# Multiplying zeros on TensorE during the serial chains of a two-layer encoder trunk

## The chip, the cores and the metric

The program runs on one core of a Trainium2 chip. The metric is the device time of one execution in microseconds (us). A core has five engines that run their own instruction streams and meet at semaphores: TensorE (PE, matrix multiplies, which it writes into the eight banks of PSUM), VectorE (DVE), ScalarE (ACT), GpSimd (POOL) and SyncE (SP, which issues most DMAs here). TensorE's clock has two levels, 1.2 and 2.4 GHz; the profile calls them a granted clock of 0.50 and 1.00.

## The reference

Input x is 256 tokens by 1024 channels in float32, with 256 memory tokens beside it. There are two layers of three sub-layers, each wrapped as x + RMSNorm(f(RMSNorm(x))):

```python
for layer in range(DEPTH):                                   # DEPTH = 2
    h = rms_norm(x, mix_pre_g[layer])
    y = hybrid_mixer(h, w_in[layer], ...)                    # MLA, GQA and differential attention,
    x = x + rms_norm(y, mix_post_g[layer])                   #   each projected, gated, summed, projected
    h = rms_norm(x, mem_pre_g[layer])
    m = rms_norm(mem, mem_norm_g[layer])
    y = memory_cross_attention(h, m, mem_wq[layer], mem_wkv[layer], mem_wo[layer])
    x = x + rms_norm(y, mem_post_g[layer])
    h = rms_norm(x, ffn_pre_g[layer])
    if layer % 2 == 0:
        y = swiglu(h, dense_w_gate[i], dense_w_up[i], dense_w_down[i])     # F = 2816
    else:
        y = moe_swiglu(h, moe_w_router[i], moe_b_router[i], ...)           # top 2 of 8 experts
    x = x + rms_norm(y, ffn_post_g[layer])
```

Every matmul works at float32 precision, and all weights (some 420 MB with the eight experts) are read once from HBM.

## The kernel before

**Tiling.** The 256 tokens are two tiles of 128 (NT = 2). A dense product takes transposed activations (8 chunks of 128 channels by 256 tokens) as the stationary operand and streams weights 512, 480 or 384 columns wide. Float32 precision is made of three fast products: both operands are split into a high and a low part, and `three` (lines 1513 to 1517) multiplies high by high, high by low and low by high.

**Weights.** SP loads raw weights into six slots; ACT copies a unit's high part (`w_hi`, L275), DVE subtracts to get the low part (`w_lo`, L280), and PE's `unit` waits for the low part. ACT may run four units ahead; it is released by PE (`s_used`).

**Activations.** After each norm, PE transposes the tokens into channels. `gained_T` (L1710) does it a token tile at a time by 16 transposes of 128x128 (L1582), each bank of four copied by ACT (high part, L622) and DVE (low part, L991); `split_ready` (L1571) makes PE wait until all four banks are copied before the matmuls that use them. `plain_T` (L1588, transposes L1595) is the form without a split, for attention operands and branch outputs.

**Order on PE.** PE's stream is written out by hand, once per layer, and runs strictly in the order of the program: the combined input projection, the three attentions with gate and branch projections filled in between, `w_out`, the memory attention, and the channel mixer. Between stages PE waits for chains on the other engines. They are of these kinds: (a) a post-norm, in which ACT sums squares, POOL makes the reciprocal root (L424 to L429) and DVE scales and adds (L1107), before `gained_T`; (b) the copies behind `gained_T`; (c) the scaling of the differential attention's rows (L1377) and the copies of its transposes (L1143), before the gate matmuls; (d) in layer 1, the router: 32 narrow matmuls (L1842), a DVE chain that finds the top two experts (L1431 to L1438), ten small instructions for the ranks in an expert (L1849 to L1853), and then the rows' way to DRAM by indirect DMAs and back into `S1`, which `gather` waits for (`s_xe`, L1861; transposes L1864).

**Experts.** Eight experts, each in eleven steps of 256 hidden columns, in pairs in a loop; each has at most 128 rows a round.

**PSUM.** Banks 0 and 1 hold scores, 2 and 3 transposes and attention outputs, 4 to 7 the accumulators. In the channel mixers banks 0 to 3 hold the outputs.

**Zeros.** The tile `zeros` (128 x 512, float32) is there already: POOL clears it at the start and uses it to clear DRAM buffers.

Of the kernel before, what the change touches and what calls it, by code (L numbers as in the profile page):

```python
# [8 lines left out]
P = 128  # L9
# [53 lines left out]
def run(work, units=None):  # L63

    for _ in islice(work, units):
        pass
# [32 lines left out]
def build(nc, A):  # L99
# [16 lines left out]
    with ctx:  # L116
        def sb(name, shape, dt=f32):
            return ctx.enter_context(nc.sbuf_tensor(name, shape, dt))

        def sem(name):  # L120
            return ctx.enter_context(nc.semaphore(name))
# [25 lines left out]
        zeros = sb("zeros", [P, 512])  # L147
# [11 lines left out]
        ps = ctx.enter_context(nc.psum_tensor("ps", [P, 8, 512], f32))  # L159
# [50 lines left out]
        s_sq1 = sem("second_tile_squares_summed")  # L210
        s_y0 = sem("dense_outputs_gained")
        s_pool = sem("pool_chain")
        s_rstd = sem("rstd_ready")
        s_rows = sem("rows_ready")
        s_acc = sem("acc_ready")
# [179 lines left out]
        def _(pool):  # L395
# [16 lines left out]
            def step(ins):  # L412
                chain[0] += 1
                ins.then_inc(s_pool, 1)
                pool.wait_ge(s_pool, chain[0])
# [97 lines left out]
            def expert_rows():  # L513
# [49 lines left out]
                for c in range(2):  # L563
                    for t in range(NT):
                        nc.gpsimd.indirect_dma_start(  # L565
                            out=ZU[:, t, D * c:D * c + D], out_offset=None, in_=yg_dram,
                            in_offset=bass.IndirectOffsetOnAxis(ap=idx[:, 2 * c + t:2 * c + t + 1], axis=0)).then_inc(s_back, 16)

            step(nc.gpsimd.memset(mhalf[:, :], -0.5))
            step(nc.gpsimd.memset(zeros[:, :], 0.0))  # L570
            pool.wait_ge(s_raw[0], 32)
            load_gain(1)
            mem_rows()
# [935 lines left out]
        def _(pe):  # L1509
            T = nc.tensor  # L1510
# [21 lines left out]
            def tok(t):  # L1532
                return lambda src, k: src[:, k, P * t:P * t + P]

            def claim(n):

                if c.acc + n > 4:
                    pe.wait_ge(s_acc_free, c.acc + n - 4)
# [28 lines left out]
            def blocks(n, w, nks, act):  # L1567
                for b in range(n):
                    yield from block(w, nks, act)

            def split_ready():  # L1571

                pe.wait_ge(s_acc_free, c.acc)
# [14 lines left out]
            def plain_T(cols, heads, width):  # L1588

                for h in range(0, heads, 2):  # L1590
                    if c.pt >= 2:
                        pe.wait_ge(s_pt_copied, c.pt - 1)
                    for n in range(2 * min(2, heads - h)):
                        hh, t = h + n // 2, n % 2
                        ins = T.transpose(ps[0:width, 2 + c.pt % 2, P * n:P * n + P], cols(t, hh), ident[:, :])  # L1595
                    ins.then_inc(s_pt, 1)
                    c.pt += 1
# [60 lines left out]
            def branch_outputs_T():  # L1658

                plain_T(lambda t, k: ZU[:, t, P * k:P * k + P], BW // P, P)  # L1660
                c.branches += 1
# [40 lines left out]
            def ffn_end(step0, u0, it0, nt, y0):  # L1702
                hid_T(step0, NSTEP - 1, 0, it0, nt)
                down(u0 + FFN_UNITS - 2, it0, step0, NSTEP - 1, nt, y0, False, True)

            def rows_ready():
                c.rows += 1
                pe.wait_ge(s_rows, c.rows)

            def gained_T(src):  # L1710

                split_T_by_tile(src, lambda t: pe.wait_ge(s_norm, NT * c.pre + t + 1))
                c.pre += 1

            pe.wait_ge(s_ident, 16)
            for L in range(DEPTH):
                gained_T(ZU)
                split_ready()
                run(blocks(3, W1C, (2, 2, 2, 2), (hT_hi, hT_lo)))

# [70 lines left out]
                attention(16, diff_scores, diff_values, DV, gated(), 12, diff=True)  # L1791
                gates = gated()
                run(gates, 4)
                rows_ready()
                branch_outputs_T()
                run(gates)

                merged = c.acc
                split_T_by_tile(S1, lambda t: pe.wait_ge(s_acc_free, merged - 2 + 2 * t))
                split_ready()  # L1800
# [1 line left out]

                pe.wait_ge(s_kmem, 16 * (L + 1))
                plain_T(lambda t, h: ZU[:, t, 1024 + P * h:1024 + P * h + P], 8, P)
                gained_T(ZU)
                split_ready()
                run(blocks(2, 512, (2, 2, 2, 2), (hT_hi, hT_lo)))
                for half in range(2):
# [15 lines left out]
                split_ready()  # L1824
                run(blocks(2, 512, (2, 2, 2, 2), (hT_hi, hT_lo)))

                gained_T(ZU)
                split_ready()
                if L == 0:
                    for half in range(2):  # L1830
                        gate_up(FFN0[0] + 2 * half, 0, 0, 0, 0, NT, (hT_hi, hT_lo), half)
                    ffn_steps(0, FFN0[0], 0, NT, (hT_hi, hT_lo), 0)
                    ffn_end(0, FFN0[0], 0, NT, 0)
                    c.done = LAYER0[1]

            pe.wait_ge(s_wrl, 1)
# [6 lines left out]
                                       wr_split[:, k, :], start=k == 0 and m == 0, stop=k == 7 and m == 1)  # L1843
            ins.then_inc(s_acc, 1)

            pe.wait_ge(s_tri, 32)
            rows_ready()
            bk = acc_bank(c.acc + 1)
# [3 lines left out]
            T.matmul(ps[:, bk, 2 * NE:3 * NE], ones, MASK[:, 0, :], start=True, stop=False)  # L1852
            T.matmul(ps[:, bk, 2 * NE:3 * NE], ones, MASK[:, 1, :], start=False, stop=True).then_inc(s_acc, 1)  # L1853

            pe.wait_ge(s_rounds, 1)
            nr = pe.value_load(rounds[0:1, 0:1], min_val=1, max_val=2)

# [98 lines left out]
```

## Time and profile before

| | |
|---|---|
| time, median of 3 runs | 1991.36 us (1988.13 to 1992.2) |
| profiled execution: time | 1991.51 us |
| profiled execution: span from the first to the last instruction | 1989.9 us |
| mean granted TensorE clock over the span | 0.962 |
| PE busy | 1810.0 us, 91% of the span |
| DVE busy | 1360.6 us, 68% |
| ACT busy | 1102.2 us, 55% |
| POOL busy | 174.5 us, 9% |
| DMA, mean | 237 GB/s, 471.59 MB |

The time of an execution lies 1.6 us above its span. Times of instructions are counted from the start of the span. The end of a matmul is modelled: a 512-column matmul is shown 0.39 us long while the next one starts 0.23 us after it, so that the cost of a matmul in a row of them is read from the distance of the starts.

### The profile page before, as it was taken

The numbers are of one execution on the slowest core, as the hardware profiler recorded it, in microseconds if no ns is written. First come the engines' busy times: TensorE is split into PE (matmuls) and PEld (weight loads), VectorE is DVE, ScalarE is ACT, GpSimd is POOL, SyncE is SP. The second block draws the span as 40 slices with busy tenths as digits, with TensorE's granted clock in tenths as the row PEclk, the third lists the DMA queues.
The fourth block names the chain that finished last, engine by engine and source line by source line (L and its number), as shares of the span: only waits on it lengthen the run. The fifth ranks groups of instructions, "written<-read, shape, count | busy, mean of one in ns | idle before, by whom it ended". The sixth has DMA issues, their size and how long they took to land. (4 is left out here: it accounts for less than half of the span.)

```text
span 1989.9 us, 25763 instructions
## 1 busy us (share of the span) xinstructions
PE 1810.0 (91%) x8238; PEld 1448.6 (73%) x8238; DVE 1360.6 (68%) x1693; ACT 1102.2 (55%) x1628; POOL 174.5 (9%) x211
## 2 busy tenths in 40 slices
PE   7899998887999789999888759999999999999993
PEld 6687776676888668787676647777777777777773
DVE  5554575655555575456555548898988888888884
ACT  4445353444444444445435347777777777777773
POOL 2160003001000106200201010000000000000001
PEclk9999999898999999999898869999999999999997
DMA  9447534334555454844333259999999999999992
GB/s 334 152 139 279 173 98 153 100 121 166 173 187 185 145 168 141 308 141 143 127 127 127 69 180 361 366 364 360 362 362 365 363 361 362 364 362 361 358 363 110
DMA packets 309781, 471.59 MB, mean 237 GB/s; under 512 B 15664, under 2 KB 226480, under 8 KB 309712
## 3 DMA queue, kind: packets, MB, share of 16 engines
q1 hardware_dynamic: 296560, 422.84, 62.6%
q0 software_dynamic: 13008, 47.78, 6.9%
q8 instruction: 42, 0.69, 0.1%
q14 instruction: 27, 0.22, 0.0%
q10 hardware_dynamic: 144, 0.07, 0.0%
HBM read 442.31 MB, written 28.31 MB: 237 GB/s over the span
## 5 line engine op out<-in xcount | busy, mean ns | idle before, releaser
L280 DVE TENSOR_TENSOR w_lo<-raw,w_hi 128x1024 fp32r<-128x1024 f32 (+2 forms) x806 | 954.5, 1224 | 267.7 <-ACT w_hi L275 260.0
L275 ACT ACTIVATE w_hi<-raw 128x1024 fp32r<-128x1024 f32 (+2 forms) x806 | 805.8, 1048 | 281.5 <-PE ps L1517 276.0
L1515 PE MATMUL ps<-w_hi,oT_hi 128*128 128x512 f32 (+1 forms) x968 | 397.8, 411 | 27.9 <-DVE oT_lo L1462 9.8
L1517 PE MATMUL ps<-w_hi,oT_lo 128*128 128x512 f32 (+1 forms) x968 | 382.0, 395 | 0.0
L1516 PE MATMUL ps<-w_lo,oT_hi 128*128 128x512 f32 (+1 forms) x968 | 380.9, 393 | 0.0
L1515 PE MATMUL ps<-w_hi,hT_hi 128*128 128x512 f32 (+1 forms) x752 | 304.0, 404 | 29.5 <-DVE hT_lo L991 8.8
L1517 PE MATMUL ps<-w_hi,hT_lo 128*128 128x512 f32 (+1 forms) x752 | 297.4, 396 | 0.0
L1516 PE MATMUL ps<-w_lo,hT_hi 128*128 128x512 f32 (+1 forms) x752 | 297.4, 395 | 0.0
L1515 PEld LDWEIGHTS ps<-w_hi,oT_hi 128*128 128x128 f32 x968 | 184.8, 191 | 81.6 <-issue 16.5
L1517 PEld LDWEIGHTS ps<-w_hi,oT_lo 128*128 128x128 f32 x968 | 184.3, 190 | 41.0
L1516 PEld LDWEIGHTS ps<-w_lo,oT_hi 128*128 128x128 f32 x968 | 185.4, 191 | 32.5
L1515 PEld LDWEIGHTS ps<-w_hi,hT_hi 128*128 128x128 f32 x752 | 144.5, 192 | 72.1 <-issue 11.2
L1515 PE MATMUL ps<-w_hi,hidT_hi 128*128 128x512 f32 x440 | 181.7, 413 | 3.6 <-DVE hidT_lo L1250 3.6
L1516 PE MATMUL ps<-w_lo,hidT_hi 128*128 128x512 f32 x440 | 172.9, 393 | 0.0
L1517 PE MATMUL ps<-w_hi,hidT_lo 128*128 128x512 f32 x440 | 171.9, 391 | 0.0
L1517 PEld LDWEIGHTS ps<-w_hi,hT_lo 128*128 128x128 f32 x752 | 144.6, 192 | 30.5
L1516 PEld LDWEIGHTS ps<-w_lo,hT_hi 128*128 128x128 f32 x752 | 144.8, 192 | 27.9
L656 ACT ACTIVATE Pr<-ps,misc 128x256 f32<-128x256 f32 x144 | 66.9, 470 | 129.7 <-DVE misc L1154 129.7
L782 ACT ACTIVATE hidT_hi<-ps 128x256 fp32r<-128x256 f32 (+1 forms) x90 | 36.7, 408 | 180.5 <-PE ps L1668 180.2
L1515 PEld LDWEIGHTS ps<-w_hi,hidT_hi 128*128 128x128 f32 x440 | 82.4, 187 | 46.9 <-DVE w_lo L280 29.7
L1517 PEld LDWEIGHTS ps<-w_hi,hidT_lo 128*128 128x128 f32 x440 | 82.6, 188 | 18.8
L1250 DVE TENSOR_TENSOR hidT_lo<-ps,hidT_hi 128x256 fp32r<-128x256 f32 (+1 forms) x99 | 44.8, 453 | 71.7 <-ACT hidT_hi L782 69.3
(205 smaller groups left out, 1483.8 us busy)
## 6 DMA issues: line engine op xcount, KB each, us to landing
raw<-in_moe_w_gate_dram SPq DMA_DIRECT2D x176, 512.0 KB, 5.1
raw<-in_moe_w_up_dram SPq DMA_DIRECT2D x176, 512.0 KB, 6.5
raw<-in_moe_w_down_dram SPq DMA_DIRECT2D x176, 512.0 KB, 5.2
raw<-in_w_in_dram SPq DMA_DIRECT2D x72, 512.0 KB, 4.7
raw<-in_mem_wkv_dram SPq DMA_DIRECT2D x32, 512.0 KB, 5.1
raw<-in_w_branch_dram SPq DMA_DIRECT2D x24, 512.0 KB, 4.6
raw<-in_w_in_dram SPq DMA_DIRECT2D x24, 480.0 KB, 5.9
raw<-in_dense_w_gate_dram SPq DMA_DIRECT2D x22, 512.0 KB, 4.0
```

Of the source, the lines that this page charges most:

```text
L275: nc.scalar.activation(w_hi[:, hi_slot(us), 0:w], raw_of(us), ACT.Copy).then_inc(s_hi, 1)
L280: nc.vector.tensor_tensor(w_lo[:, hi_slot(us), 0:w], raw_of(us), w_hi[:, hi_slot(us), 0:w].bitcast(f32), ALU.subtract).then_inc(s_lo, 1)
L656: ins = nc.scalar.activation(Pr[:, u % 2, 256 * hh:256 * hh + 256], ps[:, u % 2, 256 * hh:256 * hh + 256], ACT.Exp, bias=nmax[:, u % 4, hh ...
L782: nc.scalar.activation(hidT_hi[:, :, 0:P * nt], ps[:, 6 + par, 0:2 * P * nt].rearrange("p (k t) -> p k t", k=2), ACT.Copy).then_inc(s_hidT ...
L1250: V.tensor_tensor(hidT_lo[:, :, 0:P * nt], ps[:, 6 + par, 0:2 * P * nt].rearrange("p (k t) -> p k t", k=2), hidT_hi[:, :, 0:P * nt].bitcas ...
L1515: T.matmul(out, a_hi, b_hi, start=start, stop=False)
L1516: T.matmul(out, a_hi, b_lo, start=False, stop=False)
L1517: return T.matmul(out, a_lo, b_hi, start=False, stop=stop)
```

## The change

A helper `turn_over(n)` issues n float32 matmuls of 512 columns with `zeros` as both operands, into PSUM bank 0 (once bank 7). Nobody reads the result. It is called with fixed counts: 8 times before the first transposes (PE first waits until POOL has cleared `zeros`, whose memset moves ahead of that of `mhalf`), and then in front of or behind the transposes between stages. Per layer there are 2 and 2 around the transposes of the differential branch, 1 ahead of the transposes of the merged rows, 1 ahead of and 1 behind the `gained_T` of the memory attention, 5 or 4 ahead of that of the channel mixer and 1 behind; behind the `gained_T` of the input projection 2 or 1. Layer 0 ends with 6, the router is followed by 3, the ranks by 15. That makes 60 calls of `T.matmul`. Nothing of the reference's work is left out or reordered.

```diff
@@ POOL
+            step(nc.gpsimd.memset(zeros[:, :], 0.0))
+            nc.gpsimd.sem_inc(s_zeros, 1)
             step(nc.gpsimd.memset(mhalf[:, :], -0.5))
-            step(nc.gpsimd.memset(zeros[:, :], 0.0))
@@ PE
+            def turn_over(n, bank=0):
+
+                for _ in range(n):
+                    T.matmul(ps[:, bank, :], zeros[:, 0:P], zeros[:, :], start=True, stop=True)
...
+            pe.wait_ge(s_zeros, 1)
+            turn_over(8)
             pe.wait_ge(s_ident, 16)
             for L in range(DEPTH):
                 gained_T(ZU)
+                turn_over(2 if L == 0 else 1)
                 split_ready()
...
                 run(gates, 4)
+                turn_over(2)
                 rows_ready()
                 branch_outputs_T()
+                turn_over(2)
                 run(gates)
 
+                turn_over(1)
                 merged = c.acc
...
                 plain_T(lambda t, h: ZU[:, t, 1024 + P * h:1024 + P * h + P], 8, P)
+                turn_over(1)
                 gained_T(ZU)
+                turn_over(1)
                 split_ready()
...
+                turn_over(5 if L == 0 else 4)
                 gained_T(ZU)
+                turn_over(1)
                 split_ready()
                 if L == 0:
...
                     ffn_end(0, FFN0[0], 0, NT, 0)
+                    turn_over(6, 7)
...
             ins.then_inc(s_acc, 1)
 
+            turn_over(3)
             pe.wait_ge(s_tri, 32)
             rows_ready()
...
+            turn_over(15)
             pe.wait_ge(s_rounds, 1)
```

On PE, at the end of layer 0's memory attention, the last matmuls of `mem_wo` stand ahead of the transposes for the channel mixer (ZU holds the gained rows). Before:

```order
L1515 MATMUL ps<-w_hi,hT_hi 128x512
L1516 MATMUL ps<-w_lo,hT_hi 128x512
L1517 MATMUL ps<-w_hi,hT_lo 128x512
L1582 MATMUL ps<-ident,ZU 128x128 x16
L1515 MATMUL ps<-w_hi,hT_hi 128x512
```

Now, at the same place (line numbers are later by 2 to 7):

```order
L1517 MATMUL ps<-w_hi,hT_hi 128x512
L1518 MATMUL ps<-w_lo,hT_hi 128x512
L1519 MATMUL ps<-w_hi,hT_lo 128x512
L1540 MATMUL ps<-zeros 128x512 x5
L1589 MATMUL ps<-ident,ZU 128x128 x16
L1540 MATMUL ps<-zeros 128x512
L1517 MATMUL ps<-w_hi,hT_hi 128x512
```

Five zero products stand in the wait for the norm and one in the wait for the copies; the order of the rest is the same.

On PE, from the router's last matmuls (wr_split) over the ranks (Z holds the masks) to the load of the number of rounds. Before:

```order
L1842 MATMUL ps<-wr_split,oT_hi 128x16
L1842 MATMUL ps<-wr_split,oT_lo 128x16
L1849 MATMUL ps<-Z 128x8
L1850 MATMUL ps<-Z 128x8
L1851 MATMUL ps<-Z 128x8
L1852 MATMUL ps<-Z 128x8
L1853 MATMUL ps<-Z 128x8
L1856 TENSOR_LOAD rounds
```

Now:

```order
L1860 MATMUL ps<-wr_split,oT_hi 128x16
L1860 MATMUL ps<-wr_split,oT_lo 128x16
L1540 MATMUL ps<-zeros 128x512 x3
L1868 MATMUL ps<-Z 128x8
L1869 MATMUL ps<-Z 128x8
L1870 MATMUL ps<-Z 128x8
L1871 MATMUL ps<-Z 128x8
L1872 MATMUL ps<-Z 128x8
L1540 MATMUL ps<-zeros 128x512 x15
L1876 TENSOR_LOAD rounds
```

Three zero products now stand ahead of the ranks and fifteen ahead of the load and of the gather behind it.

## Rows read from the trace of the kernel before

**Rows 1.** The page's sections 1 and 2: engines, and clock in 40 equal slices.
```profile
PE 1810.0 (91%) x8238; PEld 1448.6 (73%) x8238; DVE 1360.6 (68%) x1693; ACT 1102.2 (55%) x1628; POOL 174.5 (9%) x211
...
PEclk9999999898999999999898869999999999999997
```

**Rows 2.** Stretches: from:to, length, busy PE, PEld, DVE, ACT, POOL, clock, DMA.
```profile
13.70:17.10 3.40, 1.20 (x6) 1.07 (x7) 3.19 (x4) 3.40 (x4) 3.40 (x7) 1.00 1.11 365
17.10:20.50 3.40, 3.40 (x10) 2.87 (x9) 1.86 (x2) 0.51 (x2) 2.46 (x5) 0.50 1.05 393
...
326.67:331.10 4.43, 4.43 (x10) 3.47 (x11) 0.00 (x0) 0.00 (x0) 2.41 (x5) 0.50 0.98 291
...
988.34:993.30 4.96, 4.96 (x12) 3.94 (x13) 0.00 (x0) 0.00 (x0) 0.00 (x0) 0.50 0.97 341
1055.37:1061.50 6.13, 6.13 (x14) 4.80 (x15) 5.88 (x5) 4.89 (x8) 1.69 (x2) 0.50 0.52 182
1139.17:1146.20 7.03, 7.00 (x32) 6.90 (x32) 2.59 (x4) 4.47 (x6) 2.65 (x5) 0.50 0.31 94
1151.90:1168.00 16.10, 0.00 (x0) 0.00 (x0) 3.83 (x12) 3.29 (x3) 4.75 (x5) 0.50 0.65 228
1172.55:1177.60 5.05, 5.05 (x12) 3.99 (x13) 3.02 (x3) 1.45 (x2) 0.00 (x0) 0.50 0.58 191
1184.00:1957.90 773.90, 763.12 (x3350) 595.75 (x3351) 681.88 (x704) 574.98 (x710) 6.93 (x13) 1.00 1.03 355
```

**Rows 3.** PE's waits, longest first: us in total, times, longest.
```profile
PE ps L1582 <- DVE ZU L1107: 22.7, 5, 7.4
```

**Rows 4.** Timeline: start, length, engine, line; first pair at half clock, second at full.
```profile
359.12 0.63 PE L1516 MATMUL ps<-w_lo,hT_hi 128*128 128x512 f32 x1
359.55 0.63 PE L1517 MATMUL ps<-w_hi,hT_lo 128*128 128x512 f32 x1
...
395.83 0.39 PE L1516 MATMUL ps<-w_lo,hT_hi 128*128 128x512 f32 x1
396.06 0.39 PE L1517 MATMUL ps<-w_hi,hT_lo 128*128 128x512 f32 x1
```

**Rows 5.** Timeline: a plain float32 product of 256 columns, at full clock.
```profile
435.32 1.96 PE L1644 MATMUL ps<-Z,PT 128*128 128x256 f32 x8 [0.95 <-DVE S L1177]
```

**Rows 6.** Timeline of the start: in brackets the engine's idle time ahead, and its releaser.
```profile
1.17 0.52 POOL L570 MEMSET zeros<- 128x512 f32 x1
...
9.40 3.65 PE L1582 MATMUL ps<-ident,ZU 128*128 128x128 f32 x16 [9.40 <-DVE ZU L1041]
...
15.90 0.46 PE L1515 MATMUL ps<-w_hi,hT_hi 128*128 128x480 f32 x1 [2.86 <-DVE w_lo L280]
```

**Rows 7.** Timeline of PE around the differential branch's transposes, layer 0.
```profile
323.20 1.09 PE L1595 MATMUL ps<-ident,ZU 128*128 128x128 f32 x8 [2.34 <-DVE ZU L1377]
326.67 0.80 PE L1515 MATMUL ps<-w_hi,oT_hi 128*128 128x512 f32 x1 [2.38 <-DVE oT_lo L1143]
```

**Rows 8.** Timeline of PE: transposes and what follows, at full and at half clock.
```profile
354.49 1.06 PE L1582 MATMUL ps<-ident,S 128*128 128x128 f32 x8 [1.74 <-DVE S L1201]
...
358.53 0.80 PE L1515 MATMUL ps<-w_hi,hT_hi 128*128 128x512 f32 x1 [1.57 <-DVE hT_lo L991]
...
675.04 3.68 PE L1582 MATMUL ps<-ident,ZU 128*128 128x128 f32 x16 [7.43 <-DVE ZU L1107]
...
680.13 0.48 PE L1515 MATMUL ps<-w_hi,hT_hi 128*128 128x480 f32 x1 [1.41 <-DVE hT_lo L991]
```

**Rows 9.** Timeline of the router, the ranks and the gather.
```profile
1143.06 0.72 POOL L429 TENSOR_TENSOR misc<-misc 128x2 f32<-128x2 f32 x1
...
1146.21 0.36 DVE L1431 SCALAR_TENSOR_TENSOR Z<-ps,misc,brt 128x8 f32<-128x8 f32 x2 [4.34 <-PE ps L1842]
...
1149.56 0.57 PE L1849 MATMUL ps<-Z 128*128 128x8 f32 x2 [3.39 <-DVE Z L1438]
...
1168.02 1.97 PE L1864 MATMUL ps<-ident,S 128*128 128x128 f32 x8 [16.19 <-DMA S<-expert_rows]
```

More of the change, by code:

```diff
@@ L212, in build @@
         s_pool = sem("pool_chain")
+        s_zeros = sem("zeros_ready")
         s_rstd = sem("rstd_ready")
```

## The prediction, made before the changed kernel was run

> **What bounds the kernel now.** I first read the page's engines and clock. PE is busy for 91% of the span, DVE for 68% [rows 1], so time goes where PE's time goes. The clock row shows nines in most slices and dips to 8 or 6 in six of the 40 slices (the 7 in the last is behind PE's work): in short stretches PE ran at 1.2 GHz. Next I asked for the busy time of such stretches [rows 2]. In each PE works without a break and nothing else holds it (326.67 to 331.10: 4.43 us busy of 4.43, DVE and ACT idle), so the low clock costs its full price there. Each such stretch stands behind a place where PE had little to do. Then the waits: the longest of PE's are the five for the norm's last step, 22.7 us in all [rows 3], and the one of 16.19 us for the experts' rows [rows 9]. The expert loop, 773.9 us of the 1989.9, has PE busy for 763.1 at full clock [rows 2], and no zeros are added in it; what comes before it can only shift it. Since PE sets the end throughout, a microsecond gained on PE ahead of the loop is one gained at the end.
>
> **The price of one zero product.** No row has it; the nearest is the float32 product of 256 columns [rows 5]. The kernel calls four of them (two heads, two key tiles) and the trace has eight rows in 1.96 us, so a call is two instructions, about 0.22 us apart ((1.96 - 0.39) / 7, with the last one's length of about 0.39 taken off). A call at 512 columns should be two instructions of 0.43 us: 0.86 us at 2.4 GHz and, as 0.43 against 0.23 us between 512-column starts shows [rows 4], about 1.71 at 1.2 GHz. The bounds are 0.46 (two instructions at the 0.23 of the fast format) and 1.71. I take 0.86, or 1.71 where the clock is low; the sixty calls are 52 to 103 us of PE work, all to be placed in idle time.
>
> **Do they fit into the waits?** A wait's slack is its idle time plus some 0.16 us, since the shown end of the last matmul is later than the next could start (0.39 against 0.23).
> - Start: PE is idle until 9.40. The memset of zeros takes 0.52 us [rows 6] and PE can begin at about 1.9. Eight calls take 6.9 us at full and 13.7 at half clock. PE's first work before, 3.65 us of transposes, was half clock (0.22 us each, as against 0.11 in rows 8) and behind it, at 13.7, the clock was 1.00 [rows 2, 6], so I expect about 4 us at half clock: 2.5 calls, then 5.5 at 0.86, together 9.0 us, until 10.9. The transposes start 1.5 us late but take 1.9 instead of 3.65. What follows is a chain of four copies and the split of the first weights (w_lo ends the wait before 15.90). Started from transposes at full clock it takes about 5.4 us, so the first matmul comes at about 16.2: +0.3 us (bounds -0.3 and +6).
> - 2 and 2 around the differential transposes: 1.72 in 2.50 and 1.72 in 2.54 us [rows 7]: nothing.
> - 1 behind a `gained_T`: 0.86 in 1.57 [rows 8]; 1.71 would be 0.14 late.
> - 6, 5 and 4 ahead of a `gained_T`: 5.2 in 7.6 [rows 8]; the other two stand in waits of the same kind, of the 22.7 us of rows 3, and fit likewise: nothing.
> - 3 behind the router: 2.6 or 5.1 in 3.55 [rows 9]. This is the one place where a half clock costs at once: up to 1.6 us on the path.
> - 15 behind the ranks: 12.9 or 25.7 in 16.35 [rows 9]. With the clock low for 4 us first: 2.5 + 12.5 calls, 15.0 us: fits with 1.3 to spare.
> Between memset and gather nothing else is queued behind a zero product but PE's own next work, and no other engine waits for zeros. POOL's mhalf comes 0.5 us later and is first used after 13 us: nothing.
>
> **What the clock gives back.** A matmul row at half clock costs 0.43 against 0.23 us [rows 4], so a fully busy low stretch gives back 0.466 of its length. All that is counted if the zeros keep the clock at 2.4 GHz across the wait.
> - Input projection, 17.10 to 20.50 low and fully busy [rows 2]: 3.40 x 0.466, -1.5 for the slightly narrower columns. With the start, **-1.2**.
> - Gate projections of both layers: 4.43 and 4.96 us low [rows 2]: -2.1 and -2.3, **-4.4**.
> - Five of the `gained_T` ran at half clock (the five of rows 3, one is 675.04): 5.09 us from the first transpose to the first matmul [rows 8]. At full clock the same step for the merged rows took 4.04 (354.49 to 358.53). Not half is saved: behind the transposes stand four copies on ACT (0.6 us) and four on DVE (0.7 us), which PE does not speed up. -1.0 each, **-5.0**.
> - Matmuls behind `gained_T` in layer 1, 1055.37 to 1061.50 low: -2.9 in full. I count half, since in layer 0 the same place had full clock at once: **-1.4**.
> - Router: 32 matmuls of 16 columns in 7.03 us [rows 2], 0.22 each, as long as a transpose at half clock; at full clock a transpose is 0.11 (1.06 for eight [rows 8]). They could end 3.4 us sooner, but the DVE chain behind them also needs the norm's factor from POOL, ready at 1143.8 [rows 9], which is 2.4 us ahead of 1146.2. So at most -2.4 comes through; -2.0, as these narrow matmuls themselves left the clock low throughout. The three zeros then have 1 us more room: +0.2. The ten rank instructions (0.21 us each, two in 0.43 between the starts): -1.1 at full, I take -0.5. **-2.3** (bounds -3.5 and +1.6).
> - Gather and first expert: eight transposes 1.97 against 1.06 us, 12 matmuls in 5.05 us low [rows 2, 9], -0.9 and -2.4, **-2.4** taken of 3.3, since 1.3 to 3.5 us of idle remain between the last zero and the rows' arrival, in which the clock can fall again.
> Sum: -1.2 - 4.4 - 5.0 - 1.4 - 2.3 - 2.4 = -16.7 us. From the profiled 1991.51 that is 1974.8. The median is 1991.36, 0.15 lower; I say **1975 us**.
> Left as they are: the short low stretches at places without zeros (I counted nine in both layers, as that behind 358.5 of rows 4; 1.5 us each). They depend on where a thin stretch of PE falls and can come or go with every shift of the program; three of them either way are 4.5 us.
>
> **What the skill says against it.** A transposes-only stretch raised the clock here: ahead of 13.70 PE had done nothing but transposes, and the clock is 1.00 from there on [rows 2, 6]. The Trainium skill, TensorE: Matmul & The Clock Gate, Part 4 on PE-mode transpose, holds that transposes do not count as PE activity for the clock. By it the `gained_T` behind the zeros would slide back to half clock and the sum would lose their 5.0 us, -11.7; the trace disagrees, and I keep -16.7.
> No row here multiplies zeros. The same page, Part 1, says of another throttle, the peak-current limiter, that all-zero operands do not trip it; that what the chip measures can depend on data is what speaks for the first rival, priced below from rows alone.
>
> **Rivals.**
> - A, slower: zero products do not count as work for the clock. Every low stretch stays and zeros at half clock outlast their waits. Start: 13.7 us from 1.9, transposes at 15.6 instead of 9.40: +6.2. Second pair at the differential branch, 3.4 in 2.5: +0.9 in each layer. One behind `gained_T`: +0.14 five times. Router: +1.6. Fifteen: 25.7 in 16.35: +9.3. Together +19.6, **2011 us**. It decides as soon as the eight at the start don't raise the clock. For it: nothing in the trace is zero. Against: transposes with an identity, mostly zeros, raised it. 0.09.
> - B, faster by half: the clock is kept, but where a chain on ACT and DVE ends last (`gained_T`, router, ranks) nothing passes. Only the matmul stretches gain: -16.7 + 5.0 + 2.3 = -9.4, **1982 us**. For it: DVE is at 68% and every one of these waits ends on it. Against: 4.04 against 5.09 in rows 8. 0.20.
> - C, no change or nearly: the low stretches move instead of vanishing (the clock falls a stage later, at unprotected places): the gains but for the gather and the first gate stretch are given back, -3 to -5, **1987.5 us**. For it: nine low stretches stand at places that get no zeros. Against: the longest ones all stand behind the waits that do. 0.07.
> - D, more: the low stretches behind the merged transposes, at 358.5 and in layer 1, go too (-3.2), and those of 1055 and the gather in full (-2.4): **1969 us**. 0.10.
> The forecast, 1970 to 1980, has 0.54.
>
> **How the numbers follow.** No change means within 0.2%, 4 us, about what this kernel's measurement can tell. Faster by more: the forecast, B, D and half of C, 0.87. Within: 0.04. Slower: A, 0.09. The range of 1968 to 1986 takes in the forecast, B, most of D and part of C, and leaves A out, about 0.83 in all.
>
> **What would show it.** In the profile after: clock 1.00 from about 7 us on and an earlier end of half clock at the start; zero calls 0.86 us long (two instructions); the stretches of rows 2 at 1.00, but for part of the router; about 4.1 us from each `gained_T` to its matmuls; mean clock above 0.98; the expert loop as long as before, and starting 14 to 18 us sooner. Wrong if the clock is still low behind the zeros (A), if a zero call takes over 1.1 us at full clock, or if the fifteen end after the rows have landed.

## The result, and the profile after

The changed kernel takes 1975.85 us (median of 6 runs, 1966.06 to 1977.49) against 1991.09 us of the kernel before (6 runs, 1987.74 to 1992.2): 15.2 us less. The ratio is 0.9918, with a 95% interval from 0.9896 to 0.9940. Forecast were 1975 us and a range of 1968 to 1986.

The profiled execution was one of the faster ones: 1972.03 us, a span of 1970.4 us against 1989.9. Its first lines answer to [rows 1] (busy time and instructions of each engine, then the clock in 40 slices):

```profile
PE 1844.3 (94%) x8358; PEld 1451.7 (74%) x8358; DVE 1359.7 (69%) x1693; ACT 1101.2 (56%) x1628; POOL 175.0 (9%) x211
...
PEclk9999999999999999999999989999999999999997
```

PE is busy 34 us longer in a span 19.5 us shorter, and DVE, ACT and POOL do the same work as before. The dips of the clock row are gone but for one and the one at the end, and the mean granted clock is 0.981 instead of 0.962 (0.977 to 0.982 over the six executions, four of them under the 0.98 that the prediction named as a sign).

The zero products, grouped by tile (length of one in ns: least, median, most):

```profile
L1540 PE MATMUL ps<-zeros x120: 590/592/1221, 1.6 to 1145.0; 128*128 128x512 f32 x120
```

Sixty calls are 120 instructions, as forecast. Fifteen calls behind the ranks are thirty of them, which start at 1132.44 and end 13.12 us later (below): 0.86 us a call at full clock.

The stretches that answer to [rows 2] (from:to, length, busy PE, PEld, DVE, ACT, POOL, granted clock, DMA):

```profile
7.70:11.50 3.80, 3.80 (x10) 1.66 (x9) 2.36 (x2) 0.00 (x0) 0.00 (x0) 1.00 1.04 389
...
325.20:328.50 3.30, 2.64 (x12) 2.07 (x12) 0.74 (x2) 0.00 (x0) 3.21 (x7) 1.00 0.94 310
976.20:981.00 4.80, 4.14 (x17) 2.47 (x16) 2.68 (x4) 1.04 (x2) 0.31 (x1) 1.00 0.73 201
1042.21:1045.50 3.29, 3.29 (x15) 2.67 (x16) 3.21 (x3) 2.64 (x4) 0.00 (x0) 1.00 0.16 32
...
1123.90:1127.05 3.15, 3.15 (x16) 3.15 (x17) 0.52 (x3) 2.03 (x5) 2.14 (x5) 0.50 0.38 108
1132.50:1145.40 12.90, 12.90 (x31) 5.54 (x30) 3.86 (x12) 3.29 (x3) 4.70 (x5) 1.00 0.69 239
1145.40:1148.50 3.10, 0.17 (x1) 0.00 (x0) 0.00 (x0) 0.00 (x0) 0.04 (x1) 0.87 0.55 188
1153.12:1158.00 4.88, 4.88 (x12) 3.82 (x13) 2.85 (x3) 1.44 (x2) 0.00 (x0) 0.50 0.55 191
1165.16:1938.30 773.14, 763.14 (x3352) 596.31 (x3353) 681.60 (x703) 574.39 (x708) 6.94 (x13) 1.00 1.03 355
```

The zeros at the start (first row) have brought the clock up. The gate matmuls of both layers (325.20 and 976.20) and those behind the memory norm of layer 1 (1042.21) now run at full clock. The second half of the router (1123.90) and the first matmuls of the experts (1153.12) do not. The expert loop takes 763.1 us of PE work in 773.1 us, as before.

Where did the time come from? The two traces hold the same 8238 matmul records once the zeros are left out, so they can be laid beside each other one by one. This table has the start of some matmuls in the trace of before, and how much later (+) or earlier (-) the same one starts in other profiled executions. A step of the sum is the difference of two rows. The experiments are those of the next section.

| start before | what begins there | changed | e10, changed again | e3, no start | e4, no router, ranks | e5, norms | e6, gates | e9, start | e7, more |
|---|---|---|---|---|---|---|---|---|---|
| 15.90 | first projection | +0.63 | -0.75 | +0.29 | +0.59 | -0.02 | -0.07 | +0.40 | +0.70 |
| 48.68 | its end | +0.94 | +0.42 | +0.91 | +0.99 | +0.11 | +1.14 | -0.30 | +1.13 |
| 323.20 | differential transposes | -0.68 | +1.78 | +0.77 | +0.91 | -0.04 | +1.22 | -3.44 | -2.54 |
| 336.14 | end of the low gate stretch | -2.75 | -0.32 | -1.30 | -1.19 | -0.19 | -0.83 | -3.29 | -4.59 |
| 470.17 | transposes of the channel mixer | -3.46 | -2.73 | -3.70 | -3.57 | -1.32 | +0.54 | -3.24 | -7.31 |
| 475.26 | matmuls behind them | -4.69 | -3.63 | -4.61 | -4.79 | -2.55 | +0.54 | -3.24 | -8.53 |
| 675.04 | transposes, layer 1 | -4.80 | -5.24 | -6.25 | -4.92 | -2.68 | -1.15 | -2.14 | -10.17 |
| 680.13 | matmuls behind them | -6.03 | -5.76 | -6.76 | -6.14 | -3.90 | -1.27 | -2.25 | -11.12 |
| 988.34 | gate matmuls, layer 1 | -9.41 | -5.00 | -3.93 | -6.08 | -3.67 | +2.19 | +0.44 | -12.22 |
| 998.04 | their end | -11.69 | -7.28 | -6.26 | -8.41 | -3.72 | -0.12 | +0.41 | -14.54 |
| 1055.37 | behind the memory norm | -13.28 | -9.64 | -7.02 | -9.99 | -4.49 | -1.71 | +0.43 | -17.36 |
| 1062.92 | the same, later | -16.12 | -12.49 | -9.89 | -12.87 | -7.36 | -4.60 | -2.46 | -20.21 |
| 1139.17 | router | -17.34 | -13.73 | -11.10 | -14.07 | -8.58 | -4.60 | -2.46 | -21.42 |
| 1145.81 | its end | -19.12 | -15.90 | -13.11 | -15.90 | -10.66 | -4.61 | -2.46 | -22.29 |
| 1149.56 | ranks | -18.15 | -14.52 | -11.90 | -15.90 | -10.67 | -4.61 | -2.47 | -21.37 |
| 1168.02 | gather | -19.43 | -15.94 | -13.20 | -16.07 | -10.86 | -4.82 | -2.85 | -22.83 |
| 1178.91 | behind the first expert's matmuls | -19.55 | -15.81 | -13.20 | -16.23 | -10.73 | -5.15 | -2.98 | -26.09 |
| 1956.59 | near the end | -20.08 | -16.20 | -13.73 | -16.70 | -11.45 | -5.90 | -3.51 | -26.61 |

At the places that were aimed at, steps are much the same from kernel to kernel: the gate stretch of layer 0 gives 2.1 us (323.20 to 336.14) in changed, e10, e3, e4, e6 and e7, and the `gained_T` of the channel mixer 1.2 in changed, e4, e5 and e7 and 0.9 in e3 and e10. Between them the columns drift by one to three us either way without a cause in the code: e3 and e4 have the same instructions between 680 and 984 as the changed kernel, yet lose 2.8 and 0.1 us there where it gains 3.4. These are the low stretches at places without zeros, which come and go. The six executions of the changed kernel fit: the mean granted clock is 0.982 in the shortest (1966.06 us) and 0.977 to 0.979 in the three longest. The clearest pair is the changed kernel and e10, the same program: they end 3.9 us apart (-20.08 against -16.20), and 4.1 us arise between 680.13 and 988.34. There e10 is at half clock for 13.6 us (6.8 from 718.3, 3.4 each from 861.6 and 933.3 in its own time) and the changed kernel for 3.4 (from 946.3). So two profiles of one kernel can be 4 us apart, and the profiled execution's 19.5 us are more than the median's 15.2. e10's trace, with a time of 1975.75 us, is the one that stands for the median.

Four more stretches bear on the sum. Each entry of this table is what the stretch gained (-) or lost (+) against the kernel before. It takes in the other runs too; e1's narrow products count as none.

| stretch before | what it is | with zero products just ahead | without |
|---|---|---|---|
| 358.53 to 362.92 | matmuls behind the merged rows' transposes, layer 0 | -1.5 in e2, e3, e4, e6, e7, e8, e10, e11; +0.1 in changed | -1.5 in e5; 0 in e1, e9 |
| 1016.54 to 1025.10 | the same, layer 1 | -1.6 in changed, e4, e6, e7, e8, e10, e11; 0 in e2, e3 | 0 in e1, e5, e9 |
| 393.44 to 396.97 | matmuls behind the memory norm, layer 0 | 0 in all nine | +2.9 in e6; 0 in e1, e9 |
| 1055.37 to 1062.92 | the same, layer 1 | -2.8 to -2.9 in all nine | -2.9 in e1, e6, e9 |

### The profile page after: what moved, and what is told of

Its sections match the earlier page's. It is cut to its first block and busy times, and to the rows that moved or that the text cites. A ratio compares the mean times of both kernels' runs of the same rounds, so it can differ in the third digit from the quotient of the medians.

```text
span 1970.4 us, 26004 instructions
## 1 busy us (share of the span) xinstructions
PE 1844.3 (94%) x8358; PEld 1451.7 (74%) x8358; DVE 1359.7 (69%) x1693; ACT 1101.2 (56%) x1628; POOL 175.0 (9%) x211
```

## The experiments

Each was timed in five or more rounds against the kernel before on the same chip; the ratio is to that kernel.

**e1: the products stay, but narrow.** The edit:

```diff
-                    T.matmul(ps[:, bank, :], zeros[:, 0:P], zeros[:, :], start=True, stop=True)
+                    T.matmul(ps[:, bank, 0:16], zeros[:, 0:P], zeros[:, 0:16], start=True, stop=True)
```

> All sixty zero products stay in their places, but 16 columns wide instead of 512, so that PE is hardly busier than before. Clock theory (the zeros gain only because they keep TensorE's clock up): the low stretches come back, mean clock about 0.962, time as before, 1988 to 1992. Rival (the gain comes from something else that the change brings, such as the memset's place or weight loads made ahead): time as changed, about 1976.

Measured: 1992.69 us, ratio 1.0001 (0.9990 to 1.0012). The page's first line and its clock row:

```profile
span 1994.1 us, 26004 instructions
...
PEclk9899999898999989999999969999999999999997
```

As many instructions as in the changed kernel (26004), in the same places, and nothing gained: mean clock 0.961 and the old dips. The gain is due to the work that the products give PE, and not to the placing of instructions or the moved memset.

**e2: numbers instead of zeros.** A tile `full` with four constants takes the place of `zeros` in the products:

```diff
+            for n in range(4):
+                step(nc.gpsimd.memset(full[:, P * n:P * n + P], (1.2345678, -0.7654321, 3.1415927, -2.7182818)[n]))
             nc.gpsimd.sem_inc(s_zeros, 1)
...
-                    T.matmul(ps[:, bank, :], zeros[:, 0:P], zeros[:, :], start=True, stop=True)
+                    T.matmul(ps[:, bank, :], full[:, 0:P], full[:, :], start=True, stop=True)
```

> The same sixty products over a tile of four non-zero constants instead of zeros (one memset of 128 columns each, at the start; the first product can begin about 1 us later). Theory (columns and rows count for the clock, not the data): 1974 to 1978, mean clock 0.98, as with zeros. Rival (data count and zeros hold the clock worse than numbers would): 3 us or more under the changed kernel, fewer low stretches behind the products.

Measured: 1973.91 us, ratio 0.9905 (0.9890 to 0.9920), clock 0.978. The intervals of this and of the changed kernel overlap wide. The products by tile:

```profile
L1543 PE MATMUL ps<-full x120: 590/592/1222, 2.7 to 1151.4; 128*128 128x512 f32 x120
```

They last as long as the zeros to a nanosecond or so, and hold the clock as well. Zeros are as good as numbers for this use, on one core.

**e3 and e11: without the start.** The eight products at the start and the two behind the first transposes are dropped; e10 is the changed kernel again, beside e11.

```diff
-            turn_over(8)
...
-                turn_over(2 if L == 0 else 1)
+                turn_over(0 if L == 0 else 1)
```

> The changed kernel without the eight products at the start and the two behind the first transposes. Theory from the two traces (the first block of the input projection waits for its weights' DMA at 33.9 us, so what the start gains is given back, and the late first transposes cost 0.8): no slower than the changed kernel, 1973 to 1976. Rival (the step as forecast, -1.2 us): 1977.

> The changed kernel without the products at the start, once more beside the changed kernel. Theory (the start gives nothing): within 1.5 us of it. Rival (the start gives 2 to 4 us): 1976 to 1980, clear above the changed kernel.

> The changed kernel once more, on the same chip as the next one, to pair them. Both theories: 1973 to 1978.

Measured: e3 1978.44 us, ratio 0.9927 (0.9913 to 0.9942). e11 1973.88 us, 0.9909 (0.9895 to 0.9924), beside e10 with 1975.87 us, 0.9918 (0.9905 to 0.9930). By the ratios the kernel without the start is once slower than the changed kernel by 1.8 us and once faster by 1.8, both within the noise. Neither median is where the theory had it: e3 is above 1973 to 1976, and e11 is 2.0 us under e10 instead of within 1.5.

**e9: the start alone.** Only those ten products are added to the kernel before.

> Only the eight products at the start and the two behind the first transposes are added to the kernel before. Theory (the first block waits for its weights' DMA and takes back what the clock gave): within 1 us of the kernel before, and a trace that is level with it or up to 1 us later at 50 us. Rival (the forecast step, or what the two comparisons without the start products hint at, 2 to 4 us): 1.2 us or more under the kernel before.

Measured: 1988.43 us, ratio 0.9991 (0.9981 to 1.0002): unclear, 1.8 us faster with an interval from 3.8 faster to 0.4 slower (3.3 by the medians, where the theory had within 1). In the table e9 and before are within 0.4 us of each other at 15.90 and 48.68, and the changed kernel is at +0.94 with the start and at +0.91 without it. So the traces show nothing gained in the first 49 us, while the times can't exclude 2 us. e3 shows how little the clock matters there: its first matmuls run at half clock from 16.19 to 21.0 (480-column matmuls 0.60 us long, against 0.38 at full clock), longer than in the kernel before, and at 48.68 it is where the changed kernel is. Its granted clock in that stretch reads 1.00, since no clock was recorded in it before 21.0; so early in a trace the lengths decide. Why nothing is gained is seen in the changed kernel's timeline. First PE (start, length, what; in brackets the idle time ahead and its releaser):

```profile
1.61 10.12 PE L1540 MATMUL ps<-zeros 128*128 128x512 f32 x16 [1.61 <-POOLq L571]
11.57 1.91 PE L1589 MATMUL ps<-ident,ZU 128*128 128x128 f32 x16
13.32 1.88 PE L1540 MATMUL ps<-zeros 128*128 128x512 f32 x4
16.54 0.46 PE L1517 MATMUL ps<-w_hi,hT_hi 128*128 128x480 f32 x1 [1.34 <-DVE w_lo L281]
...
33.88 0.49 PE L1517 MATMUL ps<-w_hi,hT_hi 128*128 128x480 f32 x1 [1.54 <-DVE w_lo L281]
```

and ACT in the same trace, then in that of before:

```profile
31.62 1.90 ACT L276 ACTIVATE w_hi<-raw 128x960 fp32r<-128x960 f32 x2 [3.69 <-DMA raw<-in_w_in_dram]
...
30.48 1.90 ACT L275 ACTIVATE w_hi<-raw 128x960 fp32r<-128x960 f32 x2 [4.30 <-DMA raw<-in_w_in_dram]
```

The eight products end at 11.7 and the transposes start 2.2 us later than in [rows 6]. The first block then does run at full clock, and PE gets ahead by 1.5 us; but ACT waits 3.69 us for the next weights to land, and at 33.88 PE stands for the 1.54 us that it had won. The kernel before has the same wait. In these traces the first block is held by DMA.

**e4: without the router's and the ranks' products.** The three and the fifteen are dropped.

```diff
-            turn_over(3)
...
-            turn_over(15)
```

> The changed kernel without the three products behind the router and the fifteen behind the ranks. Theory from the trace after (the three delay the ranks by 1.1 us, the fifteen end 3 us before the rows land and the gather runs at half clock all the same): as the changed kernel or 1 us faster, 1974 to 1977. Rival (the steps as forecast: -0.3 for the ranks and -2.4 for the gather): 2.7 us slower, 1978.5.

Measured: 1976.70 us, ratio 0.9921 (0.9900 to 0.9941), the same as the changed kernel within the noise. The changed kernel's PE timeline around them:

```profile
1126.90 4.68 PE L1540 MATMUL ps<-zeros 128*128 128x512 f32 x6
1131.41 0.28 PE L1868 MATMUL ps<-Z 128*128 128x8 f32 x2
...
1132.44 13.12 PE L1540 MATMUL ps<-zeros 128*128 128x512 f32 x30
1148.59 1.97 PE L1884 MATMUL ps<-ident,S 128*128 128x128 f32 x8 [3.03 <-DMA S<-expert_rows]
1153.12 0.79 PE L1517 MATMUL ps<-w_hi,oT_hi 128*128 128x512 f32 x1 [2.56 <-DVE oT_lo L1464]
```

and e4's:

```profile
1133.67 0.57 PE L1867 MATMUL ps<-Z 128*128 128x8 f32 x2 [3.39 <-DVE Z L1440]
1151.95 1.97 PE L1882 MATMUL ps<-ident,S 128*128 128x128 f32 x8 [16.01 <-DMA S<-expert_rows]
1156.48 0.79 PE L1517 MATMUL ps<-w_hi,oT_hi 128*128 128x512 f32 x1 [2.56 <-DVE oT_lo L1464]
```

The router's second half had brought the clock down, so that the three products took 4.68 us in place of 2.6. With no idle bracket ahead of the ranks, it was they that the ranks waited for: 1.0 us lost (from -19.12 to -18.15 in the table). The ranks, now at full clock, and the way to the gather won 1.3 us back (-18.15 to -19.43). The fifteen fitted (13.12 us in a wait of 16.15) but ended 3.03 us before the rows landed, and in these 3.03 us the clock fell: the gather's transposes take 1.97 us in both kernels, and the matmuls behind run at half clock. Eighteen products bought nothing that the times can tell. What the router gained (1.8 us in both) comes from the zeros ahead of it.

**e5 and e6: one family at a time.** e5 keeps only the products beside norm transposes, e6 only those of the differential branch and the one ahead of the merged rows' transposes. In e5's code:

```diff
-            turn_over(8)
...
-                turn_over(2 if L == 0 else 1)
+                turn_over(0 if L == 0 else 1)
...
-                turn_over(2)
                 rows_ready()
                 branch_outputs_T()
-                turn_over(2)
                 run(gates)
 
-                turn_over(1)
...
-            turn_over(3)
...
-            turn_over(15)
```

> Only the products around the transposes behind a norm stay (1 and 1 for the memory attention, 5 or 4 and 1 for the channel mixer, 6 at the end of layer 0, 1 at the start of layer 1); those at the start, in the differential branch, ahead of the merged transposes, behind the router and behind the ranks are gone. Theory, from the shifts between the two traces: about 1 us at each of the five transposes, 3 behind 1055 and 2 in the router's matmuls, so 9 to 11 us under the kernel before, 1981 to 1983. Rival (chains on ACT and DVE take the transposes' and the router's part): 3 us, 1989.

> Only the products of the differential branch (2 and 2) and the one ahead of the merged transposes stay, in both layers. Theory: the two low stretches behind them go, 2.1 and 2.3 us, so 4 to 5 us under the kernel before, 1987 to 1988.5. Rival (low stretches only move): 0 to 2 us.

Measured: e5 1983.94 us, ratio 0.9964 (0.9948 to 0.9980), 7.2 us under before; e6 1985.27 us, 0.9973 (0.9960 to 0.9986), 5.4 us under it. e6 gains 5.4 where 4 to 5 were expected and e5 7.2 where 9 to 11 were; the interval of each reaches into what was expected. Together with the start's 1.8 (uncertain) and 0.6 for the router's and ranks' products (ratio 0.9921 without them against 0.9918) they make 15.0 us, against the 16.3 that the ratio 0.9918 stands for: the parts add up. In the table both families do their steps: e6 gains 2.1 and 2.3 us at the gates and next to nothing behind 470 and 675, e5 1.2 us at each of these two and next to nothing at the gates. The second table shows one thing more for e6. It gains 1.5 and 1.6 us behind the merged transposes, ahead of which it has one product. It loses 2.9 behind the memory norm of layer 0, where it has no zeros and the clock stayed low (its own time; columns as in [rows 2]):

```profile
383.70:397.20 13.50, 10.08 (x32) 8.07 (x31) 11.20 (x12) 8.96 (x14) 2.47 (x4) 0.50 0.26 81
```

**e7 and e8: more places.** If each short low stretch stands behind a thin place, more of them can be filled. e7 is the changed kernel and, in both layers or where the place occurs:

```diff
+                turn_over(2)
                 claim(4)
                 for k in range(2):
...
                 c.pre += 1
+                turn_over(1)
                 pe.wait_ge(s_norm, NT * c.pre)
                 split_T(lambda t: S1[:, t, :], (2, 2, 2, 2))
+                turn_over(1)
...
                 split_T_by_tile(S1, lambda t: pe.wait_ge(s_acc_free, merged - 2 + 2 * t))
+                turn_over(1)
...
-                plain_T(lambda t, h: ZU[:, t, 1024 + P * h:1024 + P * h + P], 8, P)
+                plain_T(lambda t, h: ZU[:, t, 1024 + P * h:1024 + P * h + P], 4, P)
+                turn_over(2)
+                plain_T(lambda t, h: ZU[:, t, 1536 + P * h:1536 + P * h + P], 4, P)
...
                         gate_up(FFN0[0] + 2 * half, 0, 0, 0, 0, NT, (hT_hi, hT_lo), half)
+                        turn_over(1, 7)
...
             for t in range(NT):
+                if t == 1:
+                    turn_over(1)
                 for k in range(8):
...
-            turn_over(15)
+            turn_over(18)
...
                 gather(0, q0)
+                turn_over(2, 7)
                 expert_start(0, q0, pe.snap(q0 * 11))
```

> The changed kernel with products in ten more places: behind the query latents (2), ahead of and behind the transposes of the value latents or memory rows (1 and 1), behind the merged transposes (1), between the two halves of the memory keys' transposes (2), behind each half of the first gate and up products of layer 0 (1 and 1), between the router's two tiles (1), 18 in place of 15 behind the ranks, and 2 behind the first gather. Theory (each short low stretch that is left costs 1.5 us and stands behind such a gap; the gather and the first expert lose another 3): 8 to 12 us under the changed kernel, 1964 to 1968, mean clock 0.985. Rival (the stretches move to other gaps, and more products are late): within 3 us of the changed kernel.

Measured: 1965.21 us (1963.56 to 1967.07), ratio 0.9872 (0.9853 to 0.9890): 25.8 us faster than the kernel before by the medians and 10.6 faster than the changed kernel (9.2 by the ratios, since the two were timed apart), with a spread of 3.5 us instead of 11. Its clock row, and its PE timeline from the router to the first expert:

```profile
PEclk9999999999999999999999999999999999999997
```

```profile
1123.73 4.62 PE L1540 MATMUL ps<-zeros 128*128 128x512 f32 x6
1129.22 15.70 PE L1540 MATMUL ps<-zeros 128*128 128x512 f32 x36
1145.19 1.09 PE L1893 MATMUL ps<-ident,S 128*128 128x128 f32 x8 [0.27 <-DMA S<-expert_rows]
1146.12 1.88 PE L1540 MATMUL ps<-zeros 128*128 128x512 f32 x4
1148.85 0.49 PE L1517 MATMUL ps<-w_hi,oT_hi 128*128 128x512 f32 x1 [0.85 <-DVE oT_lo L1464]
```

With 18 products the wait before the gather is filled but for 0.27 us and the transposes take 1.09 us (0.9 us won). Two more products stand behind them, and the matmuls run at full clock: together 3.3 us from 1168.02 to 1178.91 in the table, what the prediction had as the most this place could give. How much of the matmuls' 2.4 us hangs on those two was not tried. The three behind the router still take 4.62 us, and the new product between the router's two tiles was a loss: the second tile runs at half clock all the same, and the router gains 0.9 us instead of 1.8 (1139.17 to 1145.81). The other places were filled together, so that no run shows the worth of each.

> As the kernel with more places, but without the eight products at the start (those behind the first transposes stay). Theory (the first block waits for its weights' DMA at about 34 us in either case): the same time as with them, within 1.5 us. Rival (the forecast for the start): 1.2 us slower.

Measured for e8, e7 without the eight at the start: 1969.62 us, ratio 0.9893 (0.9874 to 0.9911). That is 4.4 us above e7 by the medians, more than the 1.5 that the theory allowed, and four of its five executions took longer than all of e7's; the intervals of the ratios overlap. The profiled execution was e8's fastest (a span of 1964.3 us against e7's 1963.6), so that its trace doesn't show the difference. Of four comparisons on the start (e3, e11, e9, e8) three lean to a gain and one against; by the ratios they are 1.8, -1.8, 1.8 and 4.2 us, 1.5 in the mean. What the start is worth, between nothing and some 4 us, stays open; the first 49 us of the traces show nothing of it.

## Why the prediction was right, and which of its steps missed

The direction, the mechanism and the time came out as forecast, 1975 against 1975.85 us, but the closeness of the time is partly luck: the steps for the start and for the gather missed by some 4 us together, and two others that came out larger made up for them. This is the sum, with what the two traces of the changed kernel show (each entry unrounded before it is added; negative is time won):

| step | forecast | changed, profiled | e10, at the median |
|---|---|---|---|
| gates | -4.4 | -4.4 | -4.4 |
| five `gained_T` | -5.0 | -4.5 | -4.3 |
| matmuls behind 1055 | -1.4 | -2.8 | -2.9 |
| router and ranks | -2.3 | -2.1 | -2.2 |
| start | -1.2 | +0.9 | +0.4 |
| gather and first expert | -2.4 | -0.1 | +0.1 |
| behind the merged rows' transposes | 0 | -1.5 | -3.1 |
| everything else | 0 | -5.6 | +0.1 |
| sum | -16.7 | -20.1 | -16.2 |

By its steps:

- **PE sets the end, and a microsecond won ahead of the expert loop is one at the end.** Holds: the loop starts 19.6 us sooner and ends 20.1 sooner, in e5 10.7 and 11.5. The prediction's sign was a start 14 to 18 us sooner; e10 has 15.8. What doesn't hold is the reading under it, that nothing but PE holds any of the low stretches of [rows 2]: it is shown for the gates, but at 17.10 DMA's share is 1.05, and from 1151.90 PE is idle.
- **Price of a call, 0.86 us in two instructions.** Holds: 120 records, 13.12 us for fifteen.
- **Gates, -4.4.** Measured -2.1 and -2.3 (from 323.20 to 336.14 and from 988.34 to 998.04); e6 alone shows them again.
- **Five `gained_T` at -1.0 each, -5.0.** Four gave 0.8, 1.2, 1.2 and 1.2 us. The lines below are one of them; from the first transpose to the first matmul it is 3.86 us instead of the 5.09 of [rows 8]. The fifth, at 1050.28, gave nothing, since the clock was low there when it began. In all -4.5; in e10 all five gave something, 0.5 to 1.2 each. That half the transposes' gain would be taken by the copies was right in kind, so that rival B's "nothing passes" fell.

```profile
670.24 2.29 PE L1589 MATMUL ps<-ident,ZU 128*128 128x128 f32 x16 [2.28 <-DVE ZU L1109]
672.36 1.02 PE L1540 MATMUL ps<-zeros 128*128 128x512 f32 x2
674.10 0.49 PE L1517 MATMUL ps<-w_hi,hT_hi 128*128 128x480 f32 x1 [0.71 <-DVE hT_lo L993]
```

- **Matmuls behind 1055, -1.4 (half of -2.9).** Measured -2.8. But e6 and e9, which have no zeros there, gain 2.9 at the same place in their traces, and e1 as well (its shift goes from +7.3 to +4.4). So the long low stretch was a chance of the profiled execution of before, and the -2.9 against that one trace is not the change's. But the traces do point to a cost of the unfilled place: of the four traces without these zeros, before has one in layer 1 and e6 one in layer 0, of the nine with them none has any. Two of eight places at 2.9 us each make about 1.4 us for the two layers, an estimate from few cases that is as large as the half that was counted.
- **Router and ranks, -2.3.** Measured -2.1 (from 1139.17 to 1168.02), by another split: router -1.8, the three zeros +1.0 (forecast +0.2), ranks -1.0 (forecast -0.5), the way to the gather -0.3. e4 has -2.0 without any of the eighteen products, so that the gain belongs to the zeros ahead of the router.
- **Start, -1.2: missed in the traces.** The step counted 1.5 us for the stretch at half clock, on the ground that PE was busy throughout it. In its place stands a wait for DMA 13 us later (e3, e9), and the first block ends 0.9 us later than before (0.4 in e10). The row of [rows 2] for 17.10 to 20.50 had hinted at it: its DMA share is 1.05, above 1 as in the row ahead of it and in the expert loop, where the other stretches have 0.98 and less. The times can't exclude the 1.2 us (e3, e11, e9 and e8 have 1.5 in the mean); if there is such a gain, no trace shows where.
- **Gather and first expert, -2.4: missed.** Measured -0.1. The step named the risk (the idle time behind the last zero) and weighed it too low; the wait left was 3.03 us. e7 fills it, adds two products behind the gather, and gets 3.3.
- **Left as they are, 0: missed for the merged rows.** The step took the stretches behind the merged rows' transposes (358.5 and 1020.7) for places without zeros, but one zero product stands ahead of those transposes. Of 18 such places in the nine traces with it 15 have no low stretch there, of eight in the traces without it (before, e1, e5, e9) one has none. Each is worth 1.5 to 1.6 us, so that up to 3.1 us of the change had been put at nothing. No run tried this one product by itself. Rival D had priced them (-3.2).
- **Everything else.** At the other places the changed kernel's profiled execution gained 5.6 us: 1.5 between 204 and 323, 2.1 at a wait for weights near 697.9 (which e1, e5 and e6 gain in part too), and others. e10, the same program, gained nothing there in sum. So these stretches need not be fewer for the median to come out where it did. The timed experiments agree with the traces of their own kernels within some 2 us: 7.2 us for e5, whose trace has 5.7 for the five `gained_T` and 2.1 for the router, and 5.4 for e6, whose trace has 4.4 for the gates and 3.1 for the merged rows.

Rival A fell: zeros hold the clock (granted 1.00 from 7.7 on, as forecast "from about 7 us on", before any transpose). The reason given for it, that the chip might judge by data, is answered by e2. B fell with the `gained_T` and the router, which gave 6.3 us in the changed kernel's trace. D was right in its first part, the merged rows, and wrong in its second: the gather gave nothing. C has a part in it: low stretches do move, by one to three us between kernels, and at the filled places they often come back shorter. e10 is still at half clock for 3.4 us each from 383.8, 469.1 and 670.5, where before has 6.8 each; that is why these `gained_T` gave 0.5 to 0.9 us there instead of 1.2.

Of the two sentences from the Trainium skill (TensorE: Matmul & The Clock Gate, Part 4 and Part 1), the first, that transposes don't count, is contradicted by [rows 2, 6] of before, and again at 675.04. There PE did nothing for 7.43 us and then sixteen transposes at half clock [rows 8], and behind them, before any other matmul, the clock was up:

```profile
672.50:679.20 6.70, 3.68 (x16) 3.28 (x16) 5.70 (x7) 2.24 (x4) 0.00 (x0) 0.50 0.01 1
679.30:696.00 16.70, 15.83 (x72) 13.43 (x72) 8.58 (x8) 9.23 (x15) 4.14 (x6) 1.00 0.71 250
```

But transposes did not do it every time: behind the sixteen at the start e3's matmuls ran at half clock until 21.0, and in before the clock was 1.00 from 13.70 only to 17.10 and not, as the prediction has it, from there on. The second, that all-zero operands do not trip the peak-current limiter, concerns another throttle; zeros and numbers behaved alike here on one core.

## What to carry to other kernels

Where TensorE sets the end and the profile shows stretches at half clock behind short waits, products without a purpose in these waits are worth about half the length of each fully busy low stretch, if they fill the wait nearly to its end and are not late: 18 products in a wait of 16 us, with two more behind the transposes that followed, gave 3.3 us where 15 gave nothing. A product that doesn't stand in a wait costs its own length, as e7's between the router's tiles did (0.9 us). Fill every such place: low stretches at places left open turn up by chance, and here the times of one kernel spread over 11 us with them. Before counting a stretch, look whether DMA is saturated in it, since then a faster PE only waits later, and compare the same place in a second trace or layer, since a long low stretch in one profile may be luck. Two profiles of the same kernel were 4 us apart here, so take the one whose time is at the median.

## What the runs showed of the hardware

The clock can fall while PE is busy without a break. In the trace of before, in the differential attention, between 290.2 and 293.5 (busy times and clock as above):

```profile
290.20:293.50 3.30, 3.30 (x21) 2.54 (x19) 2.02 (x4) 1.50 (x4) 0.00 (x0) 1.00 0.88 308
293.60:296.90 3.30, 3.30 (x9) 2.54 (x9) 2.76 (x9) 2.31 (x9) 0.00 (x0) 0.50 0.00 0
```

What ran ahead of the fall is the score products with 32 active rows of 128, products of 64 columns and four transposes, by line (in the same 3.3 us: count, busy us, mean ns of one, idle time ahead):

```profile
L1617 PE MATMUL ps<-kT,qT 32*128 32x256 f32 x8 | 2.3, 402 | 0.0
L1644 PE MATMUL ps<-Z,PT 128*128 128x64 f32 x8 | 1.1, 262 | 0.0
L1632 PE MATMUL ps<-ident,kT 128*128 128x128 f32 x4 | 0.8, 286 | 0.0
```

The router's 16-column products, too, show no idle time, and the clock falls in the middle of them: in the changed kernel they start 0.11 us apart until 1123.8 and 0.21 from there on (0.50 at 1123.90 above). So PE's busy share in the profile doesn't tell whether the clock will stay up. That it was the 32 rows that made the difference in the attention was not tried by itself.
